# First output projection by block, scatter factors between the dots, and one store less

**Trace summary.** The page is one execution under the profiler, slowest core; times in us unless marked ns, Lnnn a source line. Parts: engine busy times, 40 slices in busy tenths (PEclk is TensorE's granted clock), DMA queues, the critical chain, the costliest instruction groups (busy, mean ns, idle before and its releaser), DMA issues.

```text
span 3165.3 us, 31866 instructions
## 1 busy us (share of the span) xinstructions
PE 2858.5 (90%) x8826; PEld 1627.8 (51%) x8826; DVE 2356.4 (74%) x4860; ACT 787.8 (25%) x1477; POOL 1832.2 (58%) x1595
## 2 busy tenths in 40 slices
PE   8999799897999889969599986777999999999997
PEld 7887544443443334424244432254566666666664
DVE  5655688867688787878878989878667666677766
ACT  4765121121332323321221211355300000010000
POOL 0000357777778777777777777765455454455442
PEclk9999899998999999989699998888999999999999
DMA  5223499999999999999999999998999999999996
GB/s 190 96 98 108 187 329 372 403 381 360 397 372 373 388 360 406 405 372 374 371 385 360 361 330 338 335 348 306 349 397 404 391 394 397 401 387 383 390 399 246
DMA packets 320096, 1079.42 MB, mean 341 GB/s; under 512 B 32320, under 2 KB 65088, under 8 KB 318912
## 3 DMA queue, kind: packets, MB, share of 16 engines
q0 software_dynamic: 221184, 805.40, 67.1%
q1 hardware_dynamic: 97456, 267.46, 22.3%
q10 hardware_dynamic: 1296, 4.72, 0.4%
HBM read 1052.29 MB, written 25.17 MB: 340 GB/s over the span
## 4 chain that ended last, share of the span: by engine, by line
PE 62%; DVE 22%; DMA 6%; issue 4%; DVEq 3%; POOL 2%; ACT 2%; ACTq 0%; SPq 0%; POOLq 0%
PE ps L1083 14%; PE ps L1117 14%; PE ps L1126 14%; DVE u_area L1557 8%; PE ps L879 7%; PE ps L888 7%; DMA v_rows<-peer_v_dram,id_now 3%; DVE acc L1582 2%; PE ps L982 2%; PE ps L903 1%; PE ps L1106 1%; DMA u_area<-peer_u_dram,id_now 1%; POOL v_rows L541 1%; DVEq L1565 1%; PE ps L948 1%
## 5 line engine op out<-in xcount | busy, mean ns | idle before, releaser
L541 POOL DMA_INDIRECT v_rows<-peer_v_dram,id_now x768 | 948.3, 1235 | 600.0 <-DVE acc L1582 284.5
L1083 PE MATMUL ps<-v_rows,diag 128*128 128x512 f32 x1912 | 909.6, 632 | 242.3 <-ACT diag L726 157.7
L531 POOL DMA_INDIRECT u_area<-peer_u_dram,id_now x768 | 853.6, 1112 | 283.6 <-issue 209.1
L1083 PEld LDWEIGHTS ps<-v_rows,diag 128*128 128x128 f32 x1912 | 379.5, 203 | 726.8 <-issue 548.2
L1557 DVE CUSTOM_DVE_ANT_0 u_area<-u_area,x_now 128x1024 f32<-128x1024 f32 x512 | 603.5, 1223 | 89.5 <-DMA u_area<-peer_u_dram,id_now 82.3
L1117 PE MATMUL ps<-v_area,du 128*128 128x256 f32 x2048 | 462.6, 379 | 0.0
L1117 PEld LDWEIGHTS ps<-v_area,du 128*128 128x128 f32 x2048 | 389.1, 190 | 106.7 <-issue 60.3
L1582 DVE SCALAR_TENSOR_TENSOR acc<-v_rows,wact,acc 128x1024 f32<-128x1024 f32 x286 | 367.2, 1284 | 30.7 <-DMA v_rows<-peer_v_dram,id_now 3.2
L1557 DVE CUSTOM_DVE_ANT_0 u_area<-u_area,x_area 128x1024 f32<-128x1024 f32 x256 | 306.3, 1220 | 6.8 <-DMA u_area<-peer_u_dram,id_now 1.7
L716 ACT ACTIVATE hact<-hdot 128x8 f32<-128x8 f32 x96 | 20.0, 209 | 1140.4 <-DVE hdot L1557 1140.4
L879 PE MATMUL ps<-x_area,w_area 128*128 128x512 f32 x640 | 279.9, 592 | 0.0
(11 more groups left out here) (220 smaller groups left out, 2962.5 us busy)
## 6 DMA issues: line engine op xcount, KB each, us to landing
du<-u_t_dram SPq DMA_DIRECT2D x128, 512.0 KB, 11.9
dv<-peer_v_dram SPq DMA_DIRECT2D x128, 512.0 KB, 12.8
w_area<-w_mix_dram SPq DMA_DIRECT2D x64, 512.0 KB, 6.5
w_area<-w_q_dram SPq DMA_DIRECT2D x32, 576.0 KB, 6.9
gate_scratch<-stage SPq DMA_DIRECT2D x8, 2048.0 KB, 10.1
u_area<-peer_u_dram,id_now POOLq DMA_INDIRECT x768, 8.0
v_rows<-peer_v_dram,id_now POOLq DMA_INDIRECT x768, 7.9
w_area<-w_gb_dram SPq DMA_DIRECT2D x16, 640.0 KB, 5.3
```

Of the source, the lines that this page charges most:

```text
L531: eng.indirect_dma_start(u_ring[s], None, peer_u, bass.IndirectOffsetOnAxis(ap=id_now[:, H // 2 % 2, k:k + 1], axis=0)).then_inc(u_in[s], 16)
L541: eng.indirect_dma_start(v_ring[s], None, peer_v, bass.IndirectOffsetOnAxis(ap=id_now[:, H // 2 % 2, k:k + 1], axis=0)).then_inc(v_in[s], 16)
L1083: mm = eng.matmul(ps[:, j, :], diag[:, s, :], v_ring[s][:, j * HALF:(j + 1) * HALF], start=False, stop=False, skip_group_check=True)
```

**Timings so far.**

| what | us |
|---|---|
| median of 3 runs | 3163.63 (3163.34 to 3165.87) |
| the profiled execution: time, span | 3167.0, 3165.3 |
| TensorE busy | 2858.5 (90%) |
| VectorE busy | 2356.4 (74%) |
| GpSimd busy | 1832.2 (58%) |
| ScalarE busy | 787.8 (25%) |

**Computes.**

```python
        y = gates[:, :, 0] * ya + gates[:, :, 1] * yb
        x = layer_norm(ALPHA * x + y @ w_out[l], ln1_g[l], ln1_b[l])
        x = layer_norm(ALPHA * x + peer(x, peer_wq[l], peer_sub_keys[l], peer_u[l], peer_v[l]),
                       ln2_g[l], ln2_b[l])

def peer(x, wq, sub_keys, u_tab, v_tab):
    q = (xt @ wq).reshape(t, PEER_HEADS, 2, D_HALF)
    scores = jnp.einsum('thpd,hpnd->thpn', q, sub_keys)
    s1, i1 = lax.top_k(scores[:, :, 0], TOPK)
    s2, i2 = lax.top_k(scores[:, :, 1], TOPK)
    ...
    top_s, pos = lax.top_k(cand_s, TOPK)
    idx = jnp.take_along_axis(cand_i, pos, axis=-1)
    gate = jax.nn.softmax(top_s, axis=-1)
    ...
        h = jnp.einsum('thkd,td->thk', u_tab[idx], xb)
        act = jax.nn.gelu(h) * gate
        return jnp.einsum('thk,thkd->td', act, v_tab[idx])
```

**Change tried.**

- The first half's output projection goes block by block in the order of `OUT_ORDER`; the low and high parts of the second half of `w_out` get buffers of their own (`o_parts`), so `w_half_used` is no longer waited for. The layer-norm pair `ln2_gb`, over which one of them lies, is loaded later.
- After the first three products block 0 is transposed and its keys of two heads are computed (`first_heads`), not of one. Query tiles keep their natural order; the first four tiles are computed for blocks 1 to 3 only.
- GpSimd gathers the first rows from slot to slot as products are done; four dots of group 0 come before the last product is taken.
- In groups with spreads VectorE makes the weights first, then one dot and one `left` factor in turn. A factor is made by eight `tensor_scalar` instructions instead of two large `tensor_tensor`. ScalarE makes the diagonals and spread copies ahead of the gelu, TensorE starts the sums two slots later than the spreads.
- x1 of the second half is not stored to DRAM.

```diff
+OUT_ORDER = ((0, 0), (0, 1), (1, 0), (2, 0), (3, 0), (1, 1), (2, 1), (3, 1))
+OUT_BANKS = (2, 3, 0, 1, 4, 6, 2, 3)
+U_FIRST = (0, 4, 1, 5, 2, 6, 3, 7)
-A4_FIRST = ((0, 1, 2, 3), (4, 5), (6, 7), (8,), ...
+A4_FIRST = ((0, 1), (2, 3, 4), (5, 6, 7), (8,), ...
@@ sync
-                eng.wait_ge(x1_ready, BPH * (h + 1))
-                eng.dma_start(x1_d[h * HALF:(h + 1) * HALF, :]..., x1).then_inc(x1_stored, 16)
                 if h < NHALF - 1:
+                    eng.wait_ge(x1_ready, BPH * (h + 1))
+                    eng.dma_start(x1_d[h * HALF:(h + 1) * HALF, :]..., x1).then_inc(x1_stored, 16)
@@ gpsimd
-            eng.wait_ge(o_mm, 2 * BPH)
+                elif H == 0:
+                    for blk in range(BPH):
+                        eng.wait_ge(o_mm, 5 + blk if blk else 2)
+                        gather_u(0, blk)
+                        gather_u(0, BPH + blk)
+                        if blk == 0:
+                            eng.wait_ge(o_mm, 5)
+                            for s in range(RING):
+                                gather_v(0, s)
@@ scalar
-                gelu(H)
-                if H:
+                if H in SPREADS:
                     diagonals(H - 1)
-                phase(H)
+                    phase(H)
+                    gelu(H)
+                else:
+                    gelu(H)
+                    if H:
+                        diagonals(H - 1)
+                    phase(H)
@@ tensor, a3_split
+                for n in range(2):
                     for k in range(KT):
+                        ...
+                        products(n, k)
+                for n in range(2, 2 * BPH):
+                    if n == 3:
                         transpose(0, 0)
+                        first_heads()
+                    ...
                     for k in range(KT):
+                        products(n, k)
@@ tensor, sums
-                for s in range(by_vector(H), RING):
-                    combine(H, s)
+                lag = 2 if beside else 0
+                for s in range(by_vector(H), RING + lag):
                     if s < len(beside):
                         spread(beside[s])
+                    if s >= lag:
+                        combine(H, s - lag)
@@ vector, spread_left
-                eng.tensor_tensor(left[q % 2][:, :, :], by_pick[:, blk, 0, t:t + SPREAD].unsqueeze(2).to_broadcast(cube),
-                                  count[:, :].unsqueeze(1).to_broadcast(cube), ALU.is_equal)
-                eng.drain()
-                eng.tensor_tensor(left[q % 2][:, :, :], left[q % 2][:, :, :],
-                                  by_pick[:, blk, 2, t:t + SPREAD].unsqueeze(2).to_broadcast(cube), ALU.mult
-                                  ).then_inc(left_ready, 1)
+                for k in range(SPREAD):
+                    last = eng.tensor_scalar(left[q % 2][:, k, :], count[:, :], by_pick[:, blk, 0, t + k:t + k + 1],
+                                             by_pick[:, blk, 2, t + k:t + k + 1], ALU.is_equal, ALU.mult)
+                last.then_inc(left_ready, 1)
@@ vector, start of the retrieval
-            for s in range(4):
-                a3(0, s)
-            first_head()
-            a3(0, 4)
+            a3(0, 1)
+            first_head(0)
+            select(0)
+            first_head(1)
+            for n in range(2, 2 * BPH - 1):
+                take_product(0, n)
+            eng.drain()
+            for s in U_FIRST[:4]:
+                dot(0, s)
+            take_product(0, 2 * BPH - 1)
@@ vector, groups
+                lefts = SPREADS.get(H, ())
+                if lefts:
+                    weights(H - 1)
-                for s in range(RING):
+                for s in U_FIRST[4:] if H == 0 else range(RING):
                     dot(H, s)
+                    if s < len(lefts):
+                        spread_left(lefts[s])
...
+                if H == 0:
+                    select(1)
                 phase(H)
```

More of the change, by code:

```diff
@@ L224, in build @@
         knock = ii[:, :].rearrange("p (b n) -> p b n", b=BPH)
-        first_q = s_a[:, 0:2 * P].rearrange("p (i t) -> p i t", i=2)
+        o_parts = [w_parts[4]] + [[nc.alloc_sbuf_tensor_at(f"o{j}_{n}", [P, TILE], F32R, offset=at + 4 * TILE * i)
+                                   for i, n in enumerate(("high", "low"))]
+                                  for j, at in ((1, ln2_at), (2, xc_at), (3, diag_at))]
+        first_q = s_a[:, 0:4 * P].rearrange("p (i t) -> p i t", i=4)
         first_knock = s_b[:, 0:P]
@@ L342, in wait_alone, with sc_free @@
             eng.sem_inc(tick, 1)
-        def tile_of(h, t):
-            return (2, 3, 0, 1)[t] if h == 0 and t < 4 else t
         def first_block_of(h, t):
-            return 1 if h == 0 and tile_of(h, t) < 2 else 0
+            return 1 if h == 0 and t < 4 else 0
         def sc_bank(h, t):
-            return SC_BANK + t % (4 if h else 2)
+            return SC_BANK + t % (4 if h or t < 8 else 2)
+        def sc_free(h, t):
+            return max(QT * h + t + (-1 if h or t < 10 else 1), 1)
         def x1_of(b):
@@ L461, in _ @@
                     eng.wait_ge(o_mm, 2 * BPH * (h + 1))
-                for j in ((2, 3, 0, 1) if h == 0 else range(4)):
+                for j in range(4):
                     if h == 0:
-                        eng.wait_ge(w_split, A3_SPLIT + 4 + j + 1)
-                    eng.dma_start(w_slot[j], w_q[tile_of(h, j)]).then_inc(w_in[j], 16)
-                eng.wait_ge(x1_ready, BPH * (h + 1))
-                eng.dma_start(x1_d[h * HALF:(h + 1) * HALF, :].rearrange("(b p) d -> p b d", p=P),
-                              x1).then_inc(x1_stored, 16)
+                        eng.wait_ge(o_split, j + 1)
+                    eng.dma_start(w_slot[j], w_q[j]).then_inc(w_in[j], 16)
                 if h < NHALF - 1:
+                    eng.wait_ge(x1_ready, BPH * (h + 1))
+                    eng.dma_start(x1_d[h * HALF:(h + 1) * HALF, :].rearrange("(b p) d -> p b d", p=P),
+                                  x1).then_inc(x1_stored, 16)
                     load_ln(ln_gb, 0, ln_in)
+                    eng.wait_ge(o_mm, 2 * BPH)
+                    load_ln(ln2_gb, 2, ln2_in)
                 with eng.Fori(1, QT // 4) as i4:
@@ L528, in gather_u @@
                 if H:
-                    wait_alone(eng, u_used, RING * (H - 1) + s + 1)
+                    wait_alone(eng, u_used, RING * (H - 1) + (U_FIRST.index(s) if H == 1 else s) + 1)
                 k = (H % 2) * RING + s
@@ L554, in _ @@
                         gather_v(H - 1, s)
+                elif H == 0:
[7 more added lines that the diff above has]
+                                gather_v(0, s)
                 else:
-                    for s in range(RING):
+                    for s in U_FIRST if H == 1 else range(RING):
                         gather_u(H, s)
-                    if H:
+                    if H > 1:
                         for s in range(RING):
@@ L678, in a3_split @@
                     high_y(i)
+                eng.wait_ge(g_b_mm, CT)
                 for j in range(4):
-                    eng.wait_ge(*((w_half_used, 6 + j + 1) if j < 3 else (o_mm, BPH)))
-                    high_w(j, 16 * (2 + CT + 2))
+                    eng.wait_ge(w_in[j], 16 * (2 + CT + 2))
+                    eng.activation(o_parts[j][0][:, :], w_slot[j][:, 0:TILE], ACT.Copy).then_inc(o_high, 1)
             def copy_transposed(h, b):
@@ L701, in a4 @@
                     eng.wait_ge(q_mm, QT * h + t + 1)
-                    if h and t >= 2:
+                    if t >= 2:
                         eng.wait_ge(sc_mm, QT * h + t - 1)
-                    elif not h:
-                        eng.wait_ge(sc_ev, QT * h + t + 1)
                     lo = first_block_of(h, t) * P
@@ L792, in _ @@
             std(0, 1, 2)
-            std(1, 2, 3)
             copy_transposed(0, 0)
-            eng.wait_ge(first_q_mm, 1)
-            eng.activation(first_q[:, :, :], ps[:, SC_BANK, 0:2 * P].rearrange("p (i t) -> p i t", i=2),
-                           ACT.Copy).then_inc(first_q_ev, 1)
+            for n in range(2):
+                eng.wait_ge(first_q_mm, n + 1)
+                eng.activation(first_q[:, 2 * n:2 * n + 2, :], ps[:, FIRST_Q[n], 0:2 * P].rearrange(
+                    "p (i t) -> p i t", i=2), ACT.Copy).then_inc(first_q_ev, 1)
             softmax_exp(0)
-            for b in (2, 3):
+            for b in (1, 2, 3):
                 std(b, b + 1, 2 + b)
-            for b in (1, 2, 3):
                 copy_transposed(0, b)
@@ L915, in transpose @@
                 eng.wait_ge(x1_ready, BPH * h + b + 1)
+                if h == 0 and b:
+                    eng.wait_ge(o_ev, 6 if b == 1 else 2 * BPH)
+                    eng.wait_ge(first_keys, 1)
                 if b >= 2:
@@ L939, in a3_split @@
[L939 to L964, removed]
@@ new lines, in first_q_of, with first_scores @@
+            def first_q_of(n, i):
```

(79 more changed lines are left out.)

41 lines of the change are left out of this document (16 added, 25 removed).

**Estimate beforehand.** Three stretches, each bound by something else: retrieval start, scatter factors (VectorE waiting for TensorE's spreads), second x1 store (DMA). 3163.6 - 13 - 18 - 2 = 3131 us, 8 times in 10 between 3108 and 3153 us.

**After the run.** New time over old: 0.9945, so faster.

The changed kernel takes 3151.28 us (median of 6 runs, 3147.86 to 3153.06), the kernel before 3164.39 us beside it. The ratio is 0.9945, with a 95% interval from 0.9933 to 0.9957: 14 to 21 us less. The profiled execution has a span of 3149.2 us, 16.1 us less than that of before.

What follows compares the result with a forecast made beforehand.

Steps and rivals of the forecast that it cites:

- The start: Start of the retrieval: with block 0's two products first, identifiers come about 15 us earlier; 13 us gained and kept.
- The factors: Scatter factors: dots between VectorE's factors fill its waits for TensorE's spreads; 18 of 32 us gained, reaching the end.
- The form of the instruction: Scatter factors: 256 small tensor_scalars at 0.3 to 0.35 us cost 77 to 90 us, against 78 us; saves nothing.
- The store of x1: Second x1 store: 2.1 MB less is 5.6 us of DMA, partly on the path; 2 us gained.
- The way to a slower kernel: Small tensor_scalars cost 115 us against 78, activations delay weights, top-key steps eat start's gain: about 3174 us; slower 0.06.

**Why the prediction was right in direction and too large in size.**

The forecast was 3131 us with a range to 3153 us; 3151.28 us was measured. That is 1.7 us inside the range, so the range held narrowly. The change wins where it was said to win, but all three terms were too large: 13, 18 and 2 us were foreseen; about 8 and 10 us came, and of the third nothing can be seen.

**The main cause.** The change won 17 us of 3164 us because engines waited less in two places, not because work was saved: VectorE's busy time went from 2356.4 to 2346.6 us. About 8 us come from the earlier start of the retrieval, and about 10 us from the new groups of scatter factors, which win only with the dots between the factors. With the new start alone the kernel took 0.9978 of the time before (0.9962 to 0.9993), with the new groups of factors alone 0.9948 (0.9932 to 0.9964). With all of the change but the factors behind the dots again, the gain of these groups was nil: the lead over the kernel before (how much earlier the gelu of a group of eight experts starts) was 5.6 us ahead of them and 5.5 us at the end, while in the changed kernel it grew from 7.6 to 17.3 us. The leads are of single executions: in six traces of kernels with the new start the lead ahead of these groups was between 0.3 and 13.1 us, so the 8 us are known no better than the timed 2 to 12 us.

**The start: 13 us foreseen, 8 us measured.** The step said that the identifiers come 15 us earlier, and that this lead is kept. They came 21.2 us earlier (337.8 for 358.9 us). What failed is the second half. The dots of the second group of eight started 20.9 us earlier, but the lead was 12.0 us at the gelu of that group (group 1) and 8.3 us at that of group 2. TensorE's query projections begin when all of x1 is transposed, and that was later than before (376.9 for 373.4 us). From then on TensorE was busy 63.3 of 64 us, where it had been busy 57.6, and the gelu of group 2 waited on ScalarE behind a copy that needed one of these projections. The term was sized at the identifiers; it had to be sized at the next engine that fills up. After group 2 the lead swings between 5 and 12 us and stands at 7.6 us in group 66. So in this trace the shift was kept, as foreseen; with the scatter named above, one trace does not prove it.

**The factors: 18 us foreseen, 10 us measured.** The step said that the dots fill the 32 us that VectorE's factors wait for TensorE, and that 18 of them come back. That the dots bring the gain is right. The size was wrong since I looked at VectorE alone. In the new order ScalarE makes eight diagonals first and the right factor behind them, and the last diagonal needs the last sum of the group before. TensorE waited 42.3 us for right factors, 2.2 us before, while the 37.7 us that its sums had waited for diagonals went to nothing. VectorE still waited 22.4 us for the spreads. With the first right factor of each group made ahead of the diagonals, and nothing else changed, the kernel took 0.986 of the time before (0.9836 to 0.9884), median 3129.21 us, and these groups gained 28.8 us in place of 9.7 us. So ScalarE's order kept back more than the change had won there. Two smaller parts were not in the sum: three more sums lie between the last spread and the dense part (13.9 us for 8.7 us), and the dense part, foreseen to pass on the whole lead, took 18.6 us of it and passed on 16.1 us.

The Trainium skill, page "ScalarE: Activation LUTs", section "What ACT_TABLE_LOAD costs", says that an activation with immediate scale and bias takes 186 ns and 0.833 ns for each element, that each pointer operand adds about 93 ns, and that activations back to back overlap by about as much. By that a diagonal, of 128 elements and with a pointer as its scale, takes 386 ns and eight of them 2.44 us, an estimate; the trace agrees, with 388 ns for one and 2.43 us for eight.

**The form of the instruction: no gain foreseen, none to speak of measured.** I had estimated 0.3 to 0.35 us for one small instruction, and so 77 to 90 us for 256. One takes 0.36 us in the trace, so the estimate for one was about right, but eight mostly stand in 2.05 to 2.14 us, as they overlap, against 2.45 us for the two large ones: 69.5 us for all 256, not 77 to 90. With the large ones in the new place VectorE was busy 9.3 us more, but the kernel took 0.9931 of the time before (0.9907 to 0.9955), which cannot be told from 0.9945: the difference fell into waits, as VectorE waited 14.4 us and not 22.4 us for the spreads.

**The store of x1: 2 us foreseen, none seen.** The bytes written went from 25.17 to 23.07 MB. The lead fell by 1.5 us across the place of the store in the changed kernel, and by 1.8 us in a kernel with the store, but in other kernels without it by 0.3 to 3.5 us. No timed run isolates the store, so whether it is worth the 2 us or nothing stays open.

**The way to a slower kernel** was put at about 3174 us. It did not come: the small instructions took less time than the large ones. Its sum also takes off the 13 us of the start, which the same sentence calls eaten; without them it gives 3187 us.

What stays open: whether the dots between the factors bring the 10 us alone, in ScalarE's old order, was not run. The two halves timed alone sum to 24 us, with 17 us for both together. The intervals (2 to 12, 11 to 22, and 14 to 21 us) allow it, and no run tells whether the two parts help each other less than they should. Nor was any run made that changes a part of the start: that a full TensorE takes up its lead is read from the traces, not tested. How much of the gain is the granted clock alone is not told apart from the waits either.

**What to carry to other kernels.**

When a wait is to be filled, list what every other engine does in the same stretch in the new order, and follow one round of the loop through all of them: the 32 us here were read from VectorE, and the next limit was eight instructions on ScalarE put in front of the one that TensorE needed. Put first, on each engine, what another engine waits for next: here moving one factor of 3.5 us ahead of 2.4 us of diagonals won 19 us or more over six groups, as one run showed. An earlier start is worth what is left of it at the next full engine, not at the instruction that became earlier: here 8 us of 21 us. And a lead of a few us needs more than one trace: six executions with the same code up to that point had leads from 0.3 to 13.1 us.

**What the hardware showed that I had not expected.**

- Small instructions of VectorE with two pointer operands overlap: one of 128x128 has a record of 0.36 us, eight of them in a row mostly take 2.05 to 2.14 us, 0.26 us each. The Trainium skill, page "VectorE: DVE Perf Modes", section "The DRAIN you can't avoid", says that the next operation does not start until the pipeline is empty, and also that one that is not held starts earlier; the trace agrees with the second. The section "Rules for kernel authors" of that page advises to keep the number of operations small. Here the measurement decides: eight small ones took 2.05 to 2.14 us, two of eight times the width 2.45 us.
- One reordering on ScalarE took 28.3 us off TensorE's wait for right factors (42.3 to 14.0 us), where at most 3.5 us in each of six groups, 21 us, had been counted. The first waits of the six groups, 3.3 to 8.2 us long, fell from 29.1 to 5.9 us, as five of them vanished; the waits for second right factors fell from 13.2 to 8.2 us.
- TensorE's granted clock was higher where TensorE waited less. From the first spreads to the dense part it was 0.85 of full speed before, 0.93 after and 0.95 with the right factor first, a mean of its two levels of 1.2 and 2.4 GHz; TensorE was idle 46.3 of 208, 34.3 of 189 and 25.9 of 176 us. One matmul of the sums took 672, 594 and 600 ns there. A spread of 16 instructions took 1.78 us between others, and 3.46 us behind a wait of 2.1 us.
